# Reordering the interleaved stages of a gated linear attention between projection products

**Trace summary.** One profiled execution on the slowest core, in us unless ns is written; L12 is line 12 of the kernel. 1 busy time (PEld: TensorE's weight loads), 2 busy tenths in 40 slices (PEclk: granted clock), 3 DMA queues, 4 the chain that ended last, 5 costly groups with the idle time before them and its releaser, 6 DMA issues.

```text
span 800.3 us, 11786 instructions
## 1 busy us (share of the span) xinstructions
PE 783.8 (98%) x4394; PEld 667.9 (83%) x4394; DVE 582.1 (73%) x835; ACT 413.3 (52%) x714; POOL 33.1 (4%) x30
## 2 busy tenths in 40 slices
PE   8999999999999999999996999999999999999997
PEld 7888888888888888898895888888888888888886
DVE  6559897987989798722664578656467777779986
ACT  8557666666666666423534535344333433365443
POOL 1550000000000000100000000000000000000000
PEclk9999999999999999999998999999999999999999
DMA  9762022102202120121011001234443333395222
GB/s 330 270 222 53 27 54 72 33 26 52 52 26 52 53 53 27 32 78 53 27 28 27 27 28 42 88 134 144 146 131 106 105 106 106 105 355 224 106 105 106
DMA packets 72483, 76.31 MB, mean 95 GB/s; under 512 B 3804, under 2 KB 57207, under 8 KB 71928
## 3 DMA queue, kind: packets, MB, share of 16 engines
q1 hardware_dynamic: 72242, 75.45, 29.6%
q10 hardware_dynamic: 198, 0.28, 0.1%
HBM read 55.79 MB, written 15.73 MB: 89 GB/s over the span
## 4 chain that ended last, share of the span: by engine, by line
PE 92%; ACT 3%; DVE 2%; issue 2%; DMA 0%; DVEq 0%; ACTq 0%
PE pj L708 27%; PE pj L833 6%; PE tr L1002 5%; PE ob L951 5%; PE sc L951 5%; PE ob L781 4%; PE ob L1002 4%; PE pj L1002 4%; PE tr L791 4%; PE sc L1002 3%; PE pj L724 3%; PE pj L814 3%; PE sc L757 2%; PE sc L756 2%; PE sc L1028 1%
## 5 line engine op out<-in xcount | busy, mean ns | idle before, releaser
L708 PE MATMUL pj<-h_lo,w_hi 128*128 128x512 f32 x336 | 133.7, 398 | 0.0
L708 PE MATMUL pj<-h_hi,w_lo 128*128 128x512 f32 x336 | 132.9, 395 | 0.0
L708 PE MATMUL pj<-h_hi,w_hi 128*128 128x512 f32 x336 | 132.7, 395 | 0.0
L1691 DVE TENSOR_TENSOR_SCAN surv<-surv,diag 128x128 f32<-128x128 f32 (+3 forms) x64 | 86.3, 1349 | 7.4 <-ACT surv L1182 7.1
L708 PEld LDWEIGHTS pj<-h_hi,w_hi 128*128 128x128 f32 x336 | 63.6, 189 | 12.7
L708 PEld LDWEIGHTS pj<-h_hi,w_lo 128*128 128x128 f32 x336 | 63.6, 189 | 12.5 <-issue 0.3
L708 PEld LDWEIGHTS pj<-h_lo,w_hi 128*128 128x128 f32 x336 | 63.6, 189 | 12.4 <-issue 0.2
L1228 ACT ACTIVATE wt_hi<-tr 128x512 fp32r<-128x512 f32 (+2 forms) x96 | 43.6, 490 | 36.5 <-PE tr L791 35.0
L1628 DVE TENSOR_TENSOR w_lo<-w_raw,w_hi 128x1024 fp32r<-128x1024 f32 x33 | 40.3, 1221 | 22.7 <-ACT w_hi L1124 22.4
L1726 DVE TENSOR_TENSOR wt_lo<-tr,wt_hi 128x512 fp32r<-128x512 f32 (+2 forms) x96 | 50.2, 550 | 7.0 <-ACT wt_hi L1228 6.4
L1695 DVE TENSOR_TENSOR beta<-beta,surv 128x128 f32<-128x128 f32 (+3 forms) x64 | 48.6, 759 | 6.5
(11 more groups left out here) (435 smaller groups left out, 1898.0 us busy)
## 6 DMA issues: line engine op xcount, KB each, us to landing
w_raw<-in_w_in SPq DMA_DIRECT2D x30, 512.0 KB, 3.8
y_scratch<-y_ring SPq DMA_DIRECT2D x28, 256.0 KB, 2.0
graw<-in_w_in SPq DMA_DIRECT2D x14, 512.0 KB, 5.1
y_back<-y_scratch SPq DMA_DIRECT2D x14, 512.0 KB, 5.3
x_t<-in_x SPq DMA_DIRECT2D x8, 512.0 KB, 6.3
wrow<-in_w_out SPq DMA_DIRECT2D x4, 1024.0 KB, 9.2
w_scratch<-wsum SPq DMA_DIRECT2D x4, 1024.0 KB, 5.0
wout_raw<-in_w_out SPq DMA_DIRECT2D x8, 512.0 KB, 8.6
```

The source lines that it names most:

```text
L708: mm = pe.matmul(pj[bank][:, :], (w_lo if p == 2 else w_hi)[:, slot, k, :], (h_lo if p == 1 else h_hi)[:, k, HALF * h:HALF * h + HALF], st ...
L1691: dve.tensor_tensor_scan(s[:, ::-1], s[:, ::-1], d[:, ::-1], 0.0, ALU.mult, ALU.add)\
```

**Starting point.**

| | before |
|---|---|
| time, median of 3 runs | 802.04 us (800.62 to 803.23) |
| profiled execution | 802.04 us, span 800.3 us |
| TensorE (PE) busy | 783.8 us, 98% of the span |
| VectorE (DVE) busy | 582.1 us, 73% |
| ScalarE (ACT) busy | 413.3 us, 52% |
| chain that ended last, share of PE | 92% |
| mean granted TensorE clock | 0.994 of full |
| v1 from, z2 from, first y product | 393.3, 427.0, 494.4 us |

**Computes.**

```
h = RMSNorm(x);  P = h @ W_in                    # x: 1024 x 1024, f32
A = stick-breaking attention (8 heads x 64)
B = gated linear attention, 4 heads, dk 64, dv 128, in chunks of 64:
    log_alpha = log_sigmoid(lr @ W_up + b) / 16;  cum = cumsum within the chunk
    q_dec = q * exp(cum) / 8;  k_inv = k * exp(-cum);  k_end = k * exp(cum_last - cum)
    S_next = exp(cum_last) * S + k_end^T v       # one state per chunk, 16 chunks
    o = mask(q_dec k_inv^T) v + q_dec S;  then RMSNorm over dv
yA = (A * silu(zA)) @ W_oA;  yB = (B * silu(zB)) @ W_oB
m = sigmoid(gA) * yA + sigmoid(gB) * yB          # gA, gB: columns of P
y = RMSNorm(x + m @ W_out)
```

**Change tried.** The list of events is ordered anew in v1, z2 and z3: log1 of pair 1 stands in v1, o of pair 1 in z3, the splits of tiles 26 and 28 between sc and the last st. The second merge-gate tile leaves the list and is computed in one piece after it, and tile 30 and the split of G's block 4 move behind the list.

```diff
-        + mix("v1", [(("kt", 0, 0), 4), (("kt", 0, 1), 12), (("sc", 0), 22), (("kv", 0), 24), (("st", 0, 0, 8), 25),
-                     (("st", 0, 8, 15), 31), (("pre", 26), 60), (("o", 0), 88), (("norm", 0), 97), (("pre", 27), 98),
-                     (("alpha", 1), 168)])
-        + mix("z2", [(("log1", 1), 0), (("out", 0, 0), 1), (("out", 0, 1), 4), (("out", 0, 2), 8), (("out", 0, 3), 12),
-                     (("log2", 1), 25)])
-        + mix("z3", [(("pre", 28), 0), (("decay", 1), 1), (("end", 1), 2), (("kt", 1, 0), 26), (("kt", 1, 1), 31),
-                     (("sc", 1), 36), (("kv", 1), 40), (("st", 1, 0, 8), 41), (("st", 1, 8, 15), 42)])
-        + [("gate",), ("gm", 0, 22), ("o", 1), ("gm", 22, 24), ("gs", 0), ("gev", 0), ("gs", 1), ("gm", 24, 48),
-           ("norm", 1), ("y30",), ("gs", 2), ("gev", 1), ("gm", 48, 68), ("out", 1, 0), ("gm", 68, 72), ("out", 1, 1),
-           ("gs", 3), ("gm", 72, 76), ("out", 1, 2), ("gm", 76, 80), ("out", 1, 3), ("gs", 4), ("gm", 80, 96)])
+        + mix("v1", [(("kt", 0, 0), 4), (("kt", 0, 1), 12), (("sc", 0), 18), (("kv", 0), 20), (("st", 0, 0, 8), 21),
+                     (("pre", 26), 30), (("st", 0, 8, 15), 31), (("o", 0), 64), (("norm", 0), 97), (("pre", 27), 98),
+                     (("alpha", 1), 124), (("log1", 1), 145)])
+        + mix("z2", [(("out", 0, 0), 1), (("out", 0, 1), 4), (("log2", 1), 6), (("decay", 1), 25), (("end", 1), 26),
+                     (("out", 0, 2), 36), (("out", 0, 3), 40)])
+        + mix("z3", [(("kt", 1, 0), 1), (("kt", 1, 1), 6), (("sc", 1), 11), (("pre", 28), 12), (("kv", 1), 14),
+                     (("st", 1, 0, 8), 15), (("st", 1, 8, 15), 18), (("o", 1), 32)])
+        + [("norm", 1)]
+        + [("gate",), ("gm", 0, 24), ("gs", 0), ("gev", 0), ("gs", 1), ("gm", 24, 34), ("out", 1, 0), ("gs", 2),
+           ("gm", 34, 38), ("out", 1, 1), ("gs", 3), ("gm", 38, 42), ("out", 1, 2), ("gm", 42, 48), ("gev", 1),
+           ("out", 1, 3)])
...
+            def gate_tile(n, slot, c0):
+                pe.wait_ge(lo_done, n + 1)
+                for m in range(2 * MM_HALF):
+                    gate_product(slot, c0, m)
...
+            gate_tile(N4 + 1, (N4 + 1) % 2, 2)
             pe.wait_ge(lo_done, 31)
...
             act.wait_ge(tr_free, R_END)
-            for k in range(5, 8):
+            for k in range(4, 8):
                 split_g(k)
...
             gate_half(1, 0)
+            y_high(30, gate_ready, 2)
             gate_half(1, 1)
...
             dve.wait_ge(tr_free, R_END)
-            for k in range(5, 8):
+            for k in range(4, 8):
                 split_g(k)
 
+            low_part(30, 0)
             low_part(31, 1)
```

More of the change, by code:

```diff
@@ L931, in _ @@
                     for m in range(ev[1], ev[2]):
-                        g, m = m // (2 * MM_HALF), m % (2 * MM_HALF)
                         if m == 0:
-                            pe.wait_ge(lo_done, N4 + g + 1)
-                        if g == 0 and m % MM_HALF == 0:
+                            pe.wait_ge(lo_done, N4 + 1)
+                        if m % MM_HALF == 0:
                             pe.wait_ge(proj_free, BANKS_END - 1 + m // MM_HALF)
-                        gate_product((N4 + g) % 2, 2 * g, m)
+                        gate_product(N4 % 2, 0, m)
                 elif kind == "out":
@@ L1283, in gate_half @@
                                bias=cols[:, 8 + 8 * g:9 + 8 * g]).then_inc(gate_free, 1)
-            def y_high(n, done_sem, done):
-                act.wait_ge(half_loaded[n % 2], 16 * ((n - 28) // 2))
-                high_part(n, n % 2, loads_of(n), done_sem, done)
             t1, t2 = t12[:, 0, :], t12[:, 1, :]
@@ L1340, in _ @@
                     split_g(ev[1])
-                elif kind == "y30":
-                    y_high(30, gate_ready, 2)
             act.wait_ge(tr_free, R_END)
-            for k in range(5, 8):
+            for k in range(4, 8):
                 split_g(k)
@@ L1366, in split_m0, with y_high @@
                 act.activation(m_hi[0][:, ks, :], mT[:, ks, 0:P], ACT.Copy).then_inc(mt_hi, 1)
+            def y_high(n, done_sem, done):
+                act.wait_ge(half_loaded[n % 2], 16 * ((n - 28) // 2))
+                high_part(n, n % 2, loads_of(n), done_sem, done)
             gate_half(1, 0)
+            y_high(30, gate_ready, 2)
             gate_half(1, 1)
@@ L1887, in _ @@
                     split_g(ev[1])
-                elif kind == "y30":
-                    low_part(30, 0)
                 elif kind == "gate":
```

**After the run.** Change in run time: +0.65%.

The kernel became slower: 807.03 us (median of 6 runs, 805.04 to 808.66) against 801.68 us of the kernel before, run beside it. The ratio is 1.0065, 95% interval 1.0046 to 1.0084.

What follows compares the result with a forecast made beforehand. TensorE was taken to bound this stage: -9.4 us of old wait and low clock plus 9.0 us of new waits is -0.4 us, with some 2 us for a probable clock drop; about 803.2 us expected, range 799.5 to 806.0 us.

Steps and rivals of the forecast that it cites:

- the wait of 6.9 us and 2.5 us of low clock in z2: TensorE's wait at pair 0's third output transpose for pair 1's gate logarithms, and the low clock after; 9.4 us go.
- new ones of 3.4, 1.4 and 4.2 us: New TensorE waits: about 3.4 us in v1, 1.4 before the alpha products, 4.2 in z3; 9.0 us together.
- the 1.4 us: Alpha products at 124 come before pair 0 is normalised, which queues behind a later bank: about 1.4 us more.
- The sum without the clock: Removed wait and low clock against the new waits: -9.4 + 9.0 is -0.4 us, if the clock stays up.
- the term for the clock: One of the two longer new waits probably lowers TensorE's clock, some 2 us; both would give 3 to 4 us.
- The rival of the prediction: State updates finish early, o stages hardly wait, clock stays high: some 6 us kept, 796 us; faster had 0.22.

**Why the prediction was wrong, with its direction right.**

The main cause: the new order puts the o stages (the output products of each head pair, which need the last state) and the alpha products of pair 1 (the first of its gate, which need the banks that the normalisation of pair 0 frees) ahead of the VectorE results that they wait for. So TensorE, which bounds this stage, stands three times instead of once, and in the profiled execution its clock fell to half in or behind every one of the three. Against the kernel before this is 1.9 us more of waits and 3.7 us more of low clock. With o and alpha moved back behind their inputs, and the kv products, state updates and output transposes of pair 1 moved later with them, the kernel took 794.13 us instead of 807.03.

- What goes: the wait of 6.9 us and 2.5 us of low clock in z2 were said to vanish. They did; after the change z2 shows no wait and a clock of 1.00. Right.
- What comes, the waits: new ones of 3.4, 1.4 and 4.2 us were forecast from VectorE's rows, 9.0 us in all. Measured: 3.02, 1.57 and 4.01, 8.6 us. Right in place, cause and size, though the 1.4 us were given without a sum; in the trace the alpha products wait for ScalarE's eviction of a bank, its table load of 1.28 us and VectorE's normalisation of 2.50 us, as was said. The sum without the clock, forecast as -0.4 us, is right too: -9.4 + 8.8 (with 0.2 us before the scores) is -0.6 us.
- What failed is the term for the clock, which was too small: "one of the two longer waits probably lowers it again, for some 2 us; both would give 3 to 4 us". All three lowered it, also the one of 1.57 us that was given no clock cost, and it stayed at half for 5.7, 3.4 and 3.4 us of work, which lost 6.2 us. With that term -0.6 + 6.2 = +5.6 us, against 5.72 us between v1 and the first y product. The forecast took one dip: 802.04 - 0.4 + 2 is 803.6 us, and its 803.2 us leave 1.6 us for the clock. So the measured 807.03 us lay above its range of 799.5 to 806.0. That the direction came out right is little to its credit: slower had a chance of 0.40 and within 0.3% one of 0.38.
- That this term is the clock, and caused by standing, was shown by filling the three waits with useless TensorE work: no dip, and 5.38 us less between v1 and the first y product (802.69 us in all), with the same VectorE chain to wait for and the same weight loads beside it.
- The rival of the prediction, in which o hardly waits and 6 us are kept (796 us), did not hold for the change as made. It is near to what the change gives with o and alpha later: with o of pair 0 and alpha of pair 1 later in v1 the kernel took 799.45 us, with o of pair 1 and the stages around it later too 794.13 us.
- VectorE's weight splits, which the change laid into the chains of state updates, add 1.0 and 1.25 us to the o waits. With them taken out alone the kernel took 802.54 us: these 2.2 us, and 2.8 us because the first wait, then 2.06 us, brought no dip in the profiled execution.

In the profiles the granted clock was 1.00 or 0.50 in every stretch of 1 us, but for those in which it changed. The Trainium skill (TensorE: Matmul & The Clock Gate, section on the HAM clock gate) says that TensorE runs at 1.2 or 2.4 GHz, and that full speed has to be earned by activity. The two levels of the profiles agree, and so does the filled kernel, whose clock stayed at 1.00. The Trainium skill's section on HAM oscillation, on the same page, tells of a kernel that pays the transition anew with every wait. The trace of the changed kernel agrees, with three dips at its three waits; with the splits taken out three waits brought two.

**What to carry to other kernels.**

Where an engine's clock follows its activity, a wait can have two prices: its length, and the work done at half speed after it; here 8.6 us of waits cost 6.2 us more. One long wait (6.9 us, 2.5 us of low clock) was cheaper than three shorter ones. In the profiles of this case eight waits of 1.57 to 6.9 us stand between v1 and the y products; seven of them were met by a dip, and each dip lost 1.6 to 2.9 us. A forecast that leaves a wait standing there should count such a dip with it. Before moving a stage forward on the bounding engine, sum up the chain of the other engine that feeds it, and place the stage behind the end of that chain rather than behind its beginning.

**What was not expected of the hardware.**

- A wait of 1.57 us was followed by a dip, twice, in the changed kernel and with the splits taken out. In the changed kernel the clock was still at 1.00 when TensorE resumed at 427.00 us and fell at 428.75 us, in the midst of dense work. A wait of 2.06 us, with the splits out, was followed by none. Length alone does not tell in these runs whether the clock falls; what else decides was not tried.
- The time of the changed kernel varies with the clock: its executions run from a span of 803.3 us at a mean clock of 0.994 to 806.9 us at 0.990. The one whose trace is read here has 0.990; three of the six timed runs have 0.992 or 0.994, so the 6.2 us are those of this execution, and by their clock less was lost in these three. With all waits away the four runs lay within 793.68 to 794.56 us, at 0.998 or 0.999.
